# The last pair of experts, reordered: its G behind the w2 products of the pair ahead of it

## The chip, the cores and the metric

The kernel runs on one core of one Trainium2 chip. The metric is the device time of one execution in microseconds; the number compared is the median over the runs.

## The reference, cut to what matters

One residual block: two attention branches, a cross attention, a hierarchical mixture of experts and a final RMS norm, on 512 tokens of width 1024 in float32. Only the experts' part and the end bear on the change:

```python
h = h + hier_moe(rms_norm(h, ffn_norm), ...)      # 32 experts, each token goes to 2 of them
return rms_norm(h, final_norm)

def expert_block(tok, gte, e):                    # w1, w3: 1024 x 512; w2: 512 x 1024, per expert
    xb = x_pad[tok]
    hb = silu(xb @ w1[e]) * (xb @ w3[e])
    return (hb @ w2[e]) * gte
```

The rows of all blocks are then added to their tokens' rows.

## The kernel before, in words

Each expert takes one block of up to 64 tokens, and two experts make a pair: expert 2p sits on partitions 0 to 63 of every result and expert 2p + 1 on 64 to 127. There are 16 pairs, 0 to 15. (Blocks beyond these go through a loop at the end, which runs only where the count `over_i` is above zero.)

For one pair the weights come in six pieces c, each 1 MB for each of the two experts: 0 and 1 are the two halves of w1 (their products give G), 2 and 3 those of w3 (they give U), 4 and 5 those of w2. The list `SEQ_W` (line 569) says in which order the pieces are loaded and used. Before the change the order in step p is: G of pair p (0, 1), w2 of pair p - 1 (4, 5), U of pair p (2, 3). SyncE issues the loads in that order into nine slots of 16 KB per partition, taken round robin by `take_place` (line 585). A load waits until the products of the slot's last user are done; these are counted in the order of `SEQ_W` by the semaphore `e_wused`, and `both_used(p, c)` is the count at which piece c of pair p has been used. For most pairs a place holds two pieces of one expert, a load of 2 MB; in the first two and the last two pairs it holds one piece of both experts (`HALVED`, line 581), two loads of 1 MB.

Each engine has its own program, written out pair by pair, and the engines wait for each other by semaphores. Work on an engine is in the order of its program. For pair p:

- TensorE transposes the pair's rows (`transpose_rows`), computes G in PSUM bank 1 and U in bank 2 (`up`, line 1992), transposes the hidden tile Hs (`turn_hidden`, line 2032), multiplies it with w2 into banks 4 and 5 (`down`, line 2041), and spreads the result over the tokens by products with a selection matrix S (`combine`, line 2061; eight sums per pair, in two halves of four, `combine_half`).
- ScalarE computes the sigmoid of G (`sg`), copies the transposed hidden tile to SBUF (`hidden`, HT) and copies the w2 result to SBUF as its high part (`output`, Yh).
- VectorE computes `gg` = G times sigmoid, then Hs = gg times gate times U, the low part Yl of the w2 result (`rest`), the eight additions of the sums to the residual h (`add_half`), and S (`owned`).

The pairs overlap. Before the change TensorE's `body(p)` (line 2075) runs, for p = 1 to 14: the first half of G's first piece, the turn of pair p - 1's hidden tile, the rest of G, w2 of pair p - 1, the transposed rows of pair p + 1, U's first piece, four sums of pair p - 1, half of U's second piece, the other four sums, the rest of U. The last pair differs in its U: `last_up` computes it in two halves of 256 columns, each piece for the first 256 columns and then for the second, in the banks 2 and 0 (`U_BANK`), VectorE makes Hs in two halves, and `turn_last(half)` transposes each half as soon as it is there. Its order on TensorE before the change:

```python
last_up(2)
combine_half(p - 1, 0)
last_up(3)
turn_last(0)
pe.wait_ge(gg_done, p + 1)
combine_half(p - 1, 1)
turn_last(1)
return
```

Behind that, the sequencer of TensorE reads the count of overflow blocks (line 2126), and `down(15, 4)` and `down(15, 5)` follow. The second four sums of pair 14 use the banks 6, 3, 7 and 1 (`comb_bank`, line 614); bank 1 is that of G, hence the wait for `gg_done`. After the last w2 products come Yh, Yl, the eight sums of pair 15, the final norm tile by tile, and the output.

Of the kernel before, what the change touches and what calls it, by code (L numbers as in the profile page):

```python
# [41 lines left out]
def build(nc, x, mem, mix_norm, w_in, lam_q1, lam_k1, lam_q2, lam_k2, diff_subln, w_branch_a, w_branch_b,  # L42
# [525 lines left out]
    NPAIR = NE // 2  # L568
    SEQ_W = []
    for p in range(NPAIR + 1):  # L570
        for q, c in ((p, 0), (p, 1), (p - 1, 4), (p - 1, 5), (p, 2), (p, 3)):
            if 0 <= q < NPAIR:
                SEQ_W += [(2 * q, c), (2 * q + 1, c)]
    W_AT = {ec: n for n, ec in enumerate(SEQ_W)}

    def both_used(p, c):

        return W_AT[2 * p + 1, c] + 1
# [75 lines left out]
    with block:  # L654
# [182 lines left out]
        def _(act):  # L837
# [247 lines left out]
            def hidden(p):  # L1085
                act.wait_ge(turned, p + 1)
                if p:
                    act.wait_ge(e_wused, both_used(p - 1, 5))
                act.activation(HT[:, :, :], ps[3][:, :].rearrange("p (f n) -> p f n", n=P), ACT.Copy).then_inc(ht_kept, 1)  # L1089
# [21 lines left out]
            for p in range(NPAIR):  # L1111
                if p:
                    hidden(p - 1)
                act.wait_ge(e_wused, both_used(p, 1))
                if p:
                    act.wait_ge(gg_done, p)
                act.activation(sg[:, :], ps[1][:, :], ACT.Sigmoid).then_inc(sg_done, 1)  # L1117
                if p:
                    output(p - 1)
                if p == 0:  # L1120

                    act.wait_ge(slots_done, 1)
                    for k, bank in enumerate((3, 6)):
                        act.wait_ge(rows_made, k + 1)
                        act.activation(slot_row[:, k, :], ps[bank][:, :], ACT.Copy).then_inc(rows_spread, 1)
                if p + 1 < NPAIR:
                    rows_kept(p + 1)
# [37 lines left out]
        def _(dve):  # L1165
# [385 lines left out]
            def add_half(p, half):  # L1551
                for j in range(NC // 2 * half, NC // 2 * (half + 1)):
                    add_one(NC * p + j, *COMB[j], comb_bank(p, j))

            def body(p):

                dve.wait_ge(sg_done, p + 1)
                dve.tensor_tensor(gg[:, :], ps[1][:, :], sg[:, :], ALU.mult).then_inc(gg_done, 1)  # L1558
                if p:
                    rest(p - 1)  # L1560
                if p + 1 < NPAIR:
                    rows_kept(p + 1)
                if p:
                    add_half(p - 1, 0)
                    if p + 1 < NPAIR:
                        add_half(p - 1, 1)
                dve.wait_ge(gg_done, p + 1)
                if p:
                    dve.wait_ge(turned, p)
                if p < NPAIR - 1:  # L1570
                    dve.wait_ge(e_wused, both_used(p, 3))
                    dve.scalar_tensor_tensor(Hs[:, :], gg[:, :], pair_gates[:, p:p + 1], ps[2][:, :],
                                             ALU.mult, ALU.mult).then_inc(h_done, 1)
                else:
                    for half, bank in enumerate(U_BANK):
                        c = slice(DE // 2 * half, DE // 2 * half + DE // 2)
                        if half == 0:
                            dve.wait_ge(u_half, 1)
                        else:
                            dve.wait_ge(e_wused, both_used(p, 3))  # L1580
                        dve.scalar_tensor_tensor(Hs[:, c], gg[:, c], pair_gates[:, p:p + 1], ps[bank][:, 0:DE // 2],
                                                 ALU.mult, ALU.mult).then_inc(h_done, 1)
                if p == NPAIR - 1:
                    add_half(p - 1, 1)
                owned(p)

            rows_kept(0)
# [75 lines left out]
        def _(pe):  # L1663
# [328 lines left out]
            def up(p, c, ks=range(4)):  # L1992
                at_ = [PLACE[2 * p + m, c] for m in (0, 1)]
                for slot, _, upto in at_:
                    pe.wait_ge(e_loaded[slot], upto)
                for k in ks:
                    kk = 4 * (c % 2) + k
                    for m, (slot, first, _) in enumerate(at_):
                        rows = slice(BLK * m, BLK * m + BLK)
                        ins = pe.matmul(ps[1 + c // 2][rows, :], XT[p % 2][:, kk, rows], eraw[slot][:, first + 512 * k:first + 512 * k + 512],  # L2000
                                        start=(kk == 0), stop=(kk == KT - 1))
                        if k == 3:
                            ins.then_inc(e_wused, 1)

            def last_up(c):

                p = NPAIR - 1
                at_ = [PLACE[2 * p + m, c] for m in (0, 1)]
                for slot, _, upto in at_:
                    pe.wait_ge(e_loaded[slot], upto)  # L2010
                for half in (0, 1):
                    h0 = DE // 2 * half
                    for k in range(4):
                        kk = 4 * (c % 2) + k
                        for m, (slot, first, _) in enumerate(at_):
                            rows = slice(BLK * m, BLK * m + BLK)
                            ins = pe.matmul(ps[U_BANK[half]][rows, 0:DE // 2], XT[p % 2][:, kk, rows],
                                            eraw[slot][:, first + 512 * k + h0:first + 512 * k + h0 + DE // 2],
                                            start=(kk == 0), stop=(kk == KT - 1))
                            if k == 3 and half:  # L2020
                                ins.then_inc(e_wused, 1)
                            elif kk == KT - 1 and m:
                                ins.then_inc(u_half, 1)

            def turn_last(half):
                p = NPAIR - 1
                pe.wait_ge(h_done, p + half + 1)
                for ff in (2 * half, 2 * half + 1):
                    ins = pe.transpose(ps[U_BANK[half]][:, P * (ff % 2):P * (ff % 2) + P], Hs[:, hidden_tile(ff, p)], ident[:, :])
                ins.then_inc(turned, 1)  # L2030
# [36 lines left out]
            def combine_half(p, half):  # L2067
                pe.wait_ge(s_done, 2 * p + 2)
                pe.wait_ge(yl_kept, 2 * p + 2)
                for j in range(NC // 2 * half, NC // 2 * (half + 1)):  # L2070
                    if half and comb_bank(p, j) == COMB_BANK[j]:
                        pe.wait_ge(comb_added, NC * p + j - NC // 2 + 1)
                    combine(*COMB[j], comb_bank(p, j))

            def body(p):
                pe.wait_ge(xt_kept, 2 * p + 2)
                if p:
                    pe.wait_ge(gg_done, p)
                    up(p, 0, (0, 1))
                    turn_hidden(p - 1)  # L2080
                    up(p, 0, (2, 3))
                    up(p, 1)
                    down(p - 1, 4)
                    down(p - 1, 5)
                else:
                    up(p, 0)
                    up(p, 1)

                    pe.wait_ge(gate_tab, 1)
                    pair_table(ps[4][:, 0:NE // 2], one_lane, slice(0, P), by_gate)  # L2090
                    pe.matmul(ps[4][:, NE // 2:NE // 2 + 1], lane[:, :], ident[:, 0:1], start=True, stop=True).then_inc(gates_found, 1)

                    pe.wait_ge(diag_made, 1)
                    for k, bank in enumerate((3, 6)):
                        pe.matmul(ps[bank][:, :], ones_f[:, :], diag[:, TT * k:TT * (k + 1), :], start=True, stop=True).then_inc(rows_made, 1)
                if p + 1 < NPAIR:
                    transpose_rows(p + 1)
                if p:
                    pe.wait_ge(h_done, p)
                if p < NPAIR - 1:  # L2100
                    up(p, 2)
                else:
                    last_up(2)
                if p:
                    combine_half(p - 1, 0)
                if p == NPAIR - 1:
                    last_up(3)
                    turn_last(0)

                    pe.wait_ge(gg_done, p + 1)  # L2110
                    combine_half(p - 1, 1)
                    turn_last(1)
                    return
                up(p, 3, (0, 1))
                if p:
                    combine_half(p - 1, 1)
                up(p, 3, (2, 3))
# [83 lines left out]
```

## Time and profile before

| what | value |
|---|---|
| median of 3 runs | 1046.39 us (1045.94, 1046.39, 1049.58) |
| profiled execution, its own time | 1047.09 us |
| its span, first to last instruction | 1045.3 us |
| TensorE matmul busy | 994.6 us, 95% |
| VectorE, ScalarE, GpSimd busy | 503.6, 343.0, 43.0 us |
| HBM read | 259.60 MB |
| queue of SyncE's loads | 248.08 MB, 59.9% of the 16 DMA engines' span |

Times in the rows are microseconds from the first instruction of the span. PE is TensorE's products, PEld its weight loads, PEldq instructions of its sequencer alone, DVE VectorE, ACT ScalarE, SP SyncE, POOL GpSimd. L2000 is the line of `up`, L2017 of `last_up`, L2053 of `down`, L2064 and L2065 of `combine`, L2038 of `turn_hidden`, L2029 of `turn_last`. A float32 product shows as two matmul instructions, and matmuls are pipelined: the start of the next row says more than the end of a row.

### The profile page before, as it was taken

Reading aid. Unit: us, or ns where it says so; the run is one execution under the profiler, and the core shown is the slowest. Engines: PE = TensorE matmul, PEld = TensorE weight load, DVE = VectorE, ACT = ScalarE, POOL = GpSimd, SP = SyncE. Lnnn points to the kernel's source line nnn. Section 1 sums busy time; section 2 is a strip of 40 time slices with the busy share of each in tenths; the row PEclk is TensorE's granted clock in tenths of the full one; section 3 lists DMA queues with packets and bytes.
Section 4 is the critical chain, followed back from the end, with each engine's and each line's share of the span. In section 5 each row is a group of like instructions: output and inputs, shape, how many; then the busy total and the mean of one; then the engine's idle time right before and its main releaser. Section 6 shows DMA issues by size and latency. Waiting matters only on the chain.

```text
span 1045.3 us, 12622 instructions
## 1 busy us (share of the span) xinstructions
PE 994.6 (95%) x4909; PEld 623.8 (60%) x4909; DVE 503.6 (48%) x917; ACT 343.0 (33%) x685; POOL 43.0 (4%) x62
## 2 busy tenths in 40 slices
PE   7999999999999999999997999999999899898994
PEld 6778867766788889877785344443443333343342
DVE  5369799866467445433337333333332232333236
ACT  6342356567772345543324211111111110111113
POOL 1000000000000000000001100000000000000001
PEclk9999999999999999999998999999999999999997
DMA  8422312112113535421397999999999999999992
GB/s 238 131 82 81 114 47 82 41 41 81 41 41 121 205 103 179 158 81 45 102 359 295 385 429 425 426 427 427 426 426 426 429 427 425 426 426 424 421 415 116
DMA packets 65583, 260.72 MB, mean 249 GB/s; under 512 B 11457, under 2 KB 39154, under 8 KB 50930
## 3 DMA queue, kind: packets, MB, share of 16 engines
q1 hardware_dynamic: 61106, 248.08, 59.9%
q0 software_dynamic: 3392, 8.39, 2.1%
q10 hardware_dynamic: 1024, 3.41, 0.9%
q8 instruction: 41, 0.67, 0.3%
q14 instruction: 20, 0.16, 0.0%
HBM read 259.60 MB, written 4.19 MB: 252 GB/s over the span
## 4 chain that ended last, share of the span: by engine, by line
PE 76%; DMA 13%; DVE 5%; issue 3%; ACT 2%; SPq 0%; DVEq 0%; POOLq 0%; ACTq 0%
PE ps L2000 16%; PE ps L1680 12%; DMA eraw<-in_w 12%; PE ps L1682 12%; PE ps L1681 12%; PE ps L2053 8%; PE ps L2064 2%; PE ps L2065 2%; PE ps L1915 1%; PE ps L1937 1%; PE ps L1857 1%; PE ps L1865 1%; PE ps L1883 1%; DVE s L1298 1%; PE ps L1987 1%
## 5 line engine op out<-in xcount | busy, mean ns | idle before, releaser
L2000 PE MATMUL ps<-eraw,XT 128*64 128x512 f32 x992 | 226.1, 598 | 11.0 <-DMA eraw<-in_w 9.8
L1249 DVE TENSOR_TENSOR wlo<-raw,whi 128x2048 fp32r<-128x2048 f32 (+2 forms) x43 | 95.9, 2231 | 116.5 <-ACT whi L931 116.3
L2000 PEld LDWEIGHTS ps<-eraw,XT 128*64 128x64 f32 x992 | 67.2, 136 | 132.2 <-issue 127.9
L2053 PE MATMUL ps<-eraw,HT 128*64 128x512 f32 x512 | 112.9, 593 | 7.5 <-issue 7.5
L1549 DVE TENSOR_TENSOR h<-ps,h 128x512 f32<-128x512 f32 x128 | 79.4, 684 | 81.5 <-PE ps L2065 81.5
L1680 PE MATMUL ps<-xT_hi,whi 128*128 128x512 f32 (+1 forms) x256 | 104.8, 409 | 1.8 <-DVE xT_lo L1256 1.8
L1681 PE MATMUL ps<-xT_lo,whi 128*128 128x512 f32 (+1 forms) x256 | 100.6, 393 | 0.0
L1682 PE MATMUL ps<-xT_hi,wlo 128*128 128x512 f32 (+1 forms) x256 | 100.5, 392 | 0.0
L931 ACT ACTIVATE whi<-raw 128x2048 fp32r<-128x2048 f32 (+2 forms) x43 | 80.2, 1864 | 46.2 <-PE ps L1682 45.8
L2053 PEld LDWEIGHTS ps<-eraw,HT 128*64 128x64 f32 x512 | 38.7, 137 | 79.5 <-issue 78.9
L1089 ACT ACTIVATE HT<-ps 128x512 f32<-128x512 f32 x15 | 9.0, 597 | 196.0 <-PE ps L2038 196.0
L1541 DVE TENSOR_TENSOR Yl<-ps,Yh 128x512 fp32r<-128x512 f32 x32 | 22.1, 692 | 95.9 <-ACT Yh L1108 95.9
L1680 PEld LDWEIGHTS ps<-xT_hi,whi 128*128 128x128 f32 (+1 forms) x256 | 48.0, 188 | 26.9 <-issue 14.7
L1558 DVE TENSOR_TENSOR gg<-ps,sg 128x512 f32<-128x512 f32 x16 | 11.1, 692 | 97.0 <-ACT sg L1117 95.0
L1682 PEld LDWEIGHTS ps<-xT_hi,wlo 128*128 128x128 f32 (+1 forms) x256 | 48.1, 188 | 11.2
L2064 PE MATMUL ps<-Yh,S 128*128 128x512 f32 x128 | 53.7, 420 | 0.3 <-DVE Yl L1541 0.3
L1681 PEld LDWEIGHTS ps<-xT_lo,whi 128*128 128x128 f32 (+1 forms) x256 | 48.1, 188 | 9.4
L1108 ACT ACTIVATE Yh<-ps 128x512 fp32r<-128x512 f32 x32 | 19.1, 597 | 99.8 <-PE ps L2053 99.8
L2065 PE MATMUL ps<-Yl,S 128*128 128x512 f32 x128 | 50.3, 393 | 0.0
L2064 PEld LDWEIGHTS ps<-Yh,S 128*128 128x128 f32 x128 | 24.0, 187 | 28.9 <-issue 23.9
L1003 ACT ACTIVATE s<-s,nmax 128x128 f32<-128x128 f32 (+3 forms) x64 | 35.3, 559 | 3.7 <-DVE nmax L1300 3.7
L1117 ACT ACTIVATE sg<-ps 128x512 f32<-128x512 f32 x16 | 9.6, 597 | 77.0 <-PE ps L2000 77.0
(323 smaller groups left out, 1569.1 us busy)
## 6 DMA issues: line engine op xcount, KB each, us to landing
eraw<-in_w SPq DMA_DIRECT2D x74, 2048.0 KB, 28.1
eraw<-in_w SPq DMA_DIRECT2D x44, 1024.0 KB, 25.8
raw<-in_w_in SPq DMA_DIRECT2D x9, 1024.0 KB, 5.2
raw<-in_w_gate SPq DMA_DIRECT2D x8, 1024.0 KB, 5.4
raw<-in_w_ckv SPq DMA_DIRECT2D x8, 1024.0 KB, 5.3
raw<-in_w_out SPq DMA_DIRECT2D x4, 1024.0 KB, 5.1
raw<-in_w_cq SPq DMA_DIRECT2D x4, 1024.0 KB, 5.2
raw<-in_w_co SPq DMA_DIRECT2D x4, 1024.0 KB, 5.2
```

The lines of the kernel that those rows point to most:

```text
L931: act.activation(whi[n % 2][:, 0:w], raw[n % RING][:, 0:w], ACT.Copy).then_inc(w_hi, 1)
L1003: act.activation(b, b, ACT.Exp, bias=nmax[:, u % 3, m:m + 1], accum_out=ssum[:, u % 3, m:m + 1]).then_inc(exp_done, 1)
L1249: dve.tensor_tensor(wlo[n % 2][:, 0:w], raw[n % RING][:, 0:w], whi[n % 2][:, 0:w].bitcast(f32), ALU.subtract).then_inc(w_lo, 1)
L1541: dve.tensor_tensor(Yl[:, c], ps[4 + n][:, :], Yh[:, c].bitcast(f32), ALU.subtract).then_inc(yl_kept, 1)
L1549: dve.tensor_tensor(v, ps[bank][:, :], v, ALU.add).then_inc(comb_added, 1)
L1680: pe.matmul(o, ahi, bhi, start=start, stop=False)
L1681: pe.matmul(o, ahi, blo, start=False, stop=False)
L1682: return pe.matmul(o, alo, bhi, start=False, stop=stop)
L2000: ins = pe.matmul(ps[1 + c // 2][rows, :], XT[p % 2][:, kk, rows], eraw[slot][:, first + 512 * k:first + 512 * k + 512], start=(kk == 0), ...
L2053: ins = pe.matmul(ps[4 + n][rows, :], HT[:, ff, rows], eraw[slot][:, first + D * f + 512 * n:first + D * f + 512 * n + 512], start=(ff == ...
L2064: pe.matmul(o, S[:, P * t:P * t + P], Yh[:, c], start=True, stop=False)
L2065: pe.matmul(o, S[:, P * t:P * t + P], Yl[:, c], start=False, stop=True).then_inc(comb_made, 1)
```

## The change

The order of pieces for the last pair becomes: w2 of pair 14, G of pair 15, U of pair 15. The loads, the places in the slots and the counts of `e_wused` follow from that list. TensorE's program for the last pair follows it: the hidden tile of pair 14 is turned first, then come its w2 products, the first G piece, the first four sums of pair 14, the second G piece, the first U piece, the other four sums, the second U piece, and the two turns of the last hidden tile. ScalarE copies the w2 result of pair 14 ahead of the sigmoid of pair 15. VectorE takes the low part and the first four additions of pair 14 ahead of gg of pair 15, and the other four ahead of Hs of pair 15. The pairs 0 to 14 keep their steps.

```diff
@@ SEQ_W
-        for q, c in ((p, 0), (p, 1), (p - 1, 4), (p - 1, 5), (p, 2), (p, 3)):
+        order = [(p, 0), (p, 1), (p - 1, 4), (p - 1, 5), (p, 2), (p, 3)]
+        if p == NPAIR - 1:
+
+            order = order[2:4] + order[0:2] + order[4:]
+        for q, c in order:
@@ ScalarE
                     hidden(p - 1)
+                if p == NPAIR - 1:
+                    output(p - 1)
                 act.wait_ge(e_wused, both_used(p, 1))
...
-                if p:
+                if 0 < p < NPAIR - 1:
                     output(p - 1)
@@ VectorE
             def body(p):
+                if p == NPAIR - 1:
+                    rest(p - 1)
+                    add_half(p - 1, 0)
 
                 dve.wait_ge(sg_done, p + 1)
                 dve.tensor_tensor(gg[:, :], ps[1][:, :], sg[:, :], ALU.mult).then_inc(gg_done, 1)
-                if p:
+                if 0 < p < NPAIR - 1:
                     rest(p - 1)
                 if p + 1 < NPAIR:
                     rows_kept(p + 1)
-                if p:
-                    add_half(p - 1, 0)
-                    if p + 1 < NPAIR:
+                    if p:
+                        add_half(p - 1, 0)
                         add_half(p - 1, 1)
+                else:
+                    add_half(p - 1, 1)
...
-                if p == NPAIR - 1:
-                    add_half(p - 1, 1)
                 owned(p)
@@ TensorE
             def body(p):
                 pe.wait_ge(xt_kept, 2 * p + 2)
+                if p == NPAIR - 1:
+                    turn_hidden(p - 1)
+                    down(p - 1, 4)
+                    down(p - 1, 5)
+                    pe.wait_ge(gg_done, p)
+                    up(p, 0)
+                    combine_half(p - 1, 0)
+                    up(p, 1)
+                    pe.wait_ge(h_done, p)
+                    last_up(2)
+                    pe.wait_ge(gg_done, p + 1)
+                    combine_half(p - 1, 1)
+                    last_up(3)
+                    turn_last(0)
+                    turn_last(1)
+                    return
...
-                if p < NPAIR - 1:
-                    up(p, 2)
-                else:
-                    last_up(2)
+                up(p, 2)
                 if p:
                     combine_half(p - 1, 0)
-                if p == NPAIR - 1:
-                    last_up(3)
-                    turn_last(0)
-
-                    pe.wait_ge(gg_done, p + 1)
-                    combine_half(p - 1, 1)
-                    turn_last(1)
-                    return
```

## Rows read from the trace of the kernel before

**Rows 1.** The page: what HBM moved, in 40 slices of the span.
```profile
GB/s 238 131 82 81 114 47 82 41 41 81 41 41 121 205 103 179 158 81 45 102 359 295 385 429 425 426 427 427 426 426 426 429 427 425 426 426 424 421 415 116
```

**Rows 2.** Timeline, TensorE in pair 14: start, duration, instruction, [idle before, releaser].
```profile
953.10 3.65 PE L2000 MATMUL ps<-eraw,XT 128*64 128x512 f32 x16 [1.65 <-DMA eraw<-in_w]
...
973.45 7.09 PE L2053 MATMUL ps<-eraw,HT 128*64 128x512 f32 x32 [1.18 <-issue]
```

**Rows 3.** Timeline, TensorE from the end of pair 14's U on.
```profile
991.10 3.65 PE L2000 MATMUL ps<-eraw,XT 128*64 128x512 f32 x16
994.68 0.75 PE L2038 MATMUL ps<-ident,Hs 128*128 128x128 f32 x4
995.36 5.37 PE L2000 MATMUL ps<-eraw,XT 128*64 128x512 f32 x24
1000.56 7.04 PE L2053 MATMUL ps<-eraw,HT 128*64 128x512 f32 x32
1008.29 3.67 PE L2017 MATMUL ps<-eraw,XT 128*64 128x256 f32 x32 [0.69 <-DMA eraw<-in_w]
1011.89 0.50 PE L2064 MATMUL ps<-Yh,S 128*128 128x512 f32 x1
...
1013.93 3.67 PE L2017 MATMUL ps<-eraw,XT 128*64 128x256 f32 x32
1017.53 0.44 PE L2029 MATMUL ps<-ident,Hs 128*128 128x128 f32 x2
...
1019.98 7.09 PE L2053 MATMUL ps<-eraw,HT 128*64 128x512 f32 x32
```

**Rows 4.** The chain that ended last: start, duration, what.
```profile
981.46 26.69 DMA eraw<-in_w
```

**Rows 5.** Windows: length, busy per engine (count), PEclk, DMA share, GB/s.
```profile
1020.00:1025.00 5.00, 5.00 (x25) 1.77 (x26) 2.11 (x4) 0.39 (x1) 0.00 (x0) 1.00 0.31 126
```

**Rows 6.** The load issued at 956.7: duration in ns, start, time to landing.
```profile
L678 SPq DMA_DIRECT2D eraw<-in_w x1: 2137/2137/2137, 956.7 to 956.7; - x1
...
DMA to landing us min/median/max: 31.5/31.5/31.5
```

**Rows 7.** Timeline, VectorE around the last pair.
```profile
993.21 0.75 DVE L1572 SCALAR_TENSOR_TENSOR Hs<-gg,pair_gates,ps 128x512 f32<-128x512 f32 x1 [0.89 <-PE ps L2000]
...
1001.43 0.69 DVE L1558 TENSOR_TENSOR gg<-ps,sg 128x512 f32<-128x512 f32 x1 [6.29 <-ACT sg L1117]
...
1008.30 0.69 DVE L1541 TENSOR_TENSOR Yl<-ps,Yh 128x512 fp32r<-128x512 f32 x1 [0.99 <-ACT Yh L1108]
1012.66 2.48 DVE L1549 TENSOR_TENSOR h<-ps,h 128x512 f32<-128x512 f32 x4 [3.67 <-PE ps L2065]
1016.02 0.48 DVE L1581 SCALAR_TENSOR_TENSOR Hs<-gg,pair_gates,ps 128x256 f32<-128x256 f32 x1 [0.88 <-PE ps L2017]
1017.68 0.48 DVE L1581 SCALAR_TENSOR_TENSOR Hs<-gg,pair_gates,ps 128x256 f32<-128x256 f32 x1 [1.18 <-PE ps L2017]
```

**Rows 8.** Timeline, ScalarE: copy of the turned hidden tile, sigmoid of the last pair.
```profile
995.47 0.60 ACT L1089 ACTIVATE HT<-ps 128x512 f32<-128x512 f32 x1 [12.66 <-PE ps L2038]
1000.80 0.60 ACT L1117 ACTIVATE sg<-ps 128x512 f32<-128x512 f32 x1 [4.74 <-PE ps L2000]
```

**Rows 9.** TensorE's sequencer, by line from 991 on: durations in ns, first and last start.
```profile
L2126 PEldq TENSOR_LOAD <-over_i x1: 483/483/483, 1018.2 to 1018.2; - x1
...
L2047 PEldq EVENT_SEMAPHORE  x2: 51/946/1842, 996.4 to 1019.2; - x2
...
L2069 PEldq EVENT_SEMAPHORE  x2: 51/51/51, 1009.6 to 1016.6; - x2
```

**Rows 10.** Windows: busy of PE, PEld, DVE, ACT, POOL, then PEclk, DMA share, GB/s.
```profile
140.00:143.00 3.00, 0.96 (x8) 0.57 (x6) 2.79 (x11) 1.98 (x8) 0.00 (x0) 1.00 0.69 244
143.00:147.00 4.00, 4.00 (x13) 2.99 (x10) 3.79 (x12) 1.44 (x6) 0.00 (x0) 0.57 0.00 0
...
950.00:953.20 3.20, 1.55 (x12) 1.11 (x12) 1.35 (x3) 1.75 (x5) 0.95 (x1) 1.00 1.00 417
```

## The prediction

> **What bounds the kernel now.** I read the page first, then TensorE's timeline of the last three pairs, then the chain of waits, and last the sequencer's own instructions behind the last pair. The page's slices show the weight stream: from the 24th slice to the last but one HBM delivers 415 to 429 GB/s [rows 1]. So through most of the expert stage the transfers set the pace, and TensorE waits a little for them in every pair: 1.65 us before the first G products of pair 14, 1.18 us before the w2 products of pair 13 [rows 2]. (Pairs are counted from 0; 14 and 15 are the last two.)
>
> The end is another regime. Behind the wait at 973.45 TensorE's timeline has one more hole: 0.69 us before the first U products of pair 15, at 1008.29 [rows 3]. The chain puts it down to the load issued at 981.46, landed at 1008.15 [rows 4]. From there to the end of the last w2 products, at 1019.98 + 7.09, TensorE's rows name no hole [rows 3], and the last bytes move inside the window from 1020 to 1025 at a mean of 126 GB/s; at the stream's 420 that is about 1.5 us of traffic, a few more for the landing [rows 5]. So the stream has only 0.69 us in hand against TensorE at pair 15, and what follows is a serial list of TensorE work. The change matters only through this list: from 992.89 (the last U product of pair 14 issued: 991.10 plus half of the 3.58 us that its row lasts until the next begins) to 1019.98, the first w2 product of pair 15. That is 27.09 us, 0.69 of them a hole: 26.40 us of work [rows 3].
>
> **Loads.** The four pieces of w2 of pair 14 and the four of G of pair 15 change places in the queue; number, size and contiguous length stay. Every wait of the sync engine ahead of a load asks for a slot's last user; the swap fills slots 7, 8, 0 and 1, which no later load takes, so no wait of it changes. Landings by position stay: the one that was the first half of G of pair 15 and is now the first half of w2 of pair 14 lands 31.5 us after 956.7, at 988.2 [rows 6]; the next three follow in equal steps up to the U piece at 1008.15 [rows 4], some 5.0 us each: about 993, 998, 1003. Cost zero, and none of them is late in the sum below.
>
> **TensorE, front part.** Before, half of pair 15's first G products stood between the end of pair 14's U and the transposes of pair 14's hidden tile, and 24 products stood between the transposes and the w2 products. They covered a chain of three engines that now lies bare: VectorE's Hs starts at 993.21 and takes 0.75, to 993.96 [rows 7]; a hop of 0.05; the transposes take 0.75 [rows 3], to 994.76; ScalarE's copy HT starts 0.04 behind them, as now at 995.47 behind 994.68 + 0.75, and takes 0.60 [rows 8], to 995.40; then a hop and one or two waits of the sequencer, which I put at 0.25 together (rows below). The w2 products of pair 14 start at 995.65. Work in this stretch is only the transposes' 0.68 (994.68 to 995.36), so the new hole is 995.65 - 992.89 - 0.68 = **2.08 us**. Bounds: 1.8 without any hop, 2.4 with hops twice as long.
>
> **TensorE, middle.** w2 of pair 14, 7.04, to 1002.69; first G half, 3.58, to 1006.27; four sums, 2.04 as from 1011.89 to 1013.93, to 1008.31; second G half, 3.58, to 1011.89; first U half, 3.60, to 1015.49; four sums, to 1017.53; second U half, 3.60, to X = 1021.13 [rows 3]. The sums now part the two G halves, which costs a start more: 2 x 3.58 against the 1.79 + 5.20 of before, **+0.17**. The hole of 0.69 goes, since U starts 3.7 us after its landing: **-0.69**. The covers for the rest: the sums need Yl, ready about 1.4 us after the w2 products' end (1007.60 to 1008.30 + 0.69), under 3.58 of G. The last four sums need the bank of G, that is gg of pair 15: sigmoid 0.2 behind the G products, 0.60, then 0.69, some 1.6 us together [rows 7, 8], under 3.60 of U. ScalarE now copies Y before this sigmoid, and VectorE takes Yl and the first four additions (2.48) before gg; they end near 1009.5, ahead of 1011.9. The other four additions now come before Hs of pair 15 and end near 1019, before its first half is ready at X - 3.60 + 2.09 = 1019.6 (the 2.09 as from 1013.93 to 1016.02). All cost nothing; a late addition would delay Hs, by at most 2.48.
>
> **TensorE, end.** Before, the last four sums stood between the two last transposes and hid the wait for the second half of Hs. Now nothing stands there. That half starts 3.75 behind the start of the second U products (1013.93 to 1017.68) and takes 0.48 [rows 3, 7]: done at X + 0.63. Then comes a step that no engine row shows: in program order the sequencer reads a register (the count of overflow blocks, L2126) between the last transposes and the w2 products of pair 15. It began at 1018.2, when Hs had ended at 1017.68 + 0.48 = 1018.16, and a wait of the sequencer behind it (L2047) began at 1019.2 [rows 9]: 1.1 us from the end of Hs until the next product could be handed on. Before, the array still had the sums to run meanwhile, and that hid it. I take it that a wait holds the sequencer, since it also passed the wait at L2069 at 1016.6, just behind the first half of Hs, 1016.02 + 0.48 [rows 7, 9], while products issued earlier were still running. So the w2 products start at X + 0.63 + 1.10 = X + 1.73. Before, 1017.53 to 1019.98 went to two turns and the sums, 2.45; less 2.04 of sums leaves 0.41. The end costs 1.73 - 0.41 = **+1.32**. Bounds: 0.4, if the read is done while Hs is awaited, and 1.6, if the read does not start as promptly.
>
> The Trainium skill, "Advanced Engine Details and Errata", section Sequencer Loop, says that engine instructions are pushed into a queue and wait for their semaphores there, while others can be read behind them. By that the read would run ahead of the transposes' wait and cost nothing, and the sum would be the second rival's. The two coincidences in the rows speak against it for this engine.
>
> **The sum.** 2.08 + 0.17 - 0.69 + 1.32 = **+2.88 us**; the w2 products of pair 15 start at 1022.86. Their second half comes 3.5 later, past the last bytes [rows 5], and what follows (copies, sums, norm, output) has the same order as before. The profiled execution took 1047.09 (span 1045.3), so 1049.97 by its own time. It stands 0.70 above the median of the three runs, 1046.39; on that median the forecast is **1049.3**, slower by 0.28%. A change under 0.5% can hardly be told from none for this kernel, so my word for it is "the same", with the small shift to the slow side. With all bounds the sum lies between 1.7 and 3.6 us: 1048.1 to 1050.0, the likeliest case's own range.
>
> **Rivals.**
> 1. Loads late, not slower. If the stream ran behind TensorE, U of pair 15 would set the end in both kernels: before, 1019.98 + x for a landing later by x; after, 1008.29 + x + 3.60 + 2.04 + 3.60 + 1.73 = 1019.26 + x, once that exceeds 1022.86. It breaks even at x = 2.9 and is worth 0.7 from x = 3.6 on: 1045.7. For it: TensorE does wait for loads in every earlier pair. Against: in hand are 0.69 us, and the rate is even [rows 1]. Chance 0.07.
> 2. The register is read ahead. Then the end is X + 0.63 + 0.05 + 0.21 (one turn) = X + 0.89, the sum 2.04 us: 1048.4. Against it the two coincidences. Chance 0.15.
> 3. The clock falls, clearly slower. From 140 to 143 TensorE was busy for 0.96 us of 3, and from 143 to 147 it was granted 0.57 of its clock, that is some 3.4 us at 1.2 GHz in place of 2.4, 1.7 us lost. From 950 to 953.2 it was busy for 1.55 of 3.2 and kept 1.00 [rows 10]. The new front hole leaves the transposes' 0.75 and some 0.5 of products in 3. From the moment that the grant leaves 1.00 there, the price is due: 2.88 + 1.7, so 1051.0, and more if the low stretch lasts longer. Chance 0.10. My forecast being "the same", this is the case on its other side.
> The forecast keeps 0.68.
>
> **How the numbers follow.** Forecast and second rival (0.83) lie within 1048.1 to 1050.0; half a us to one us either way is for how far a median of some runs strays (the three shown lie 3.6 apart). The range 1046.8 to 1051.4 takes in the short form of the clock's fall and leaves out late loads and a long fall. Faster by over 0.5% (below 1041.2) no case gives: 0.02 for the unforeseen. Slower by over 0.5% (above 1051.6) needs the long fall of the clock or an unseen stall: 0.07. The rest, 0.91, is within 0.5%.
>
> **What would show it.** In TensorE's timeline: a hole of about 0.9 before the transposes L2038, put down to VectorE's Hs, another before the w2 products at 995.65; no DMA wait before L2017; the second L2029 late behind Hs, and the last w2 products at about 1022.9, with the read L2126 some 0.05 behind the second half of Hs. If the last w2 products start by 1020 the front hole was hidden; if the read stands before the end of Hs, the second rival holds; if the granted clock leaves 1.00 before 1030, the third. A DMA wait before L2017 would speak for the first. A span outside 1045.5 to 1049.5 would make the sum wrong.

## The result, and the profile after

The changed kernel takes 1051.02 us in the median of 9 runs, the kernel before 1046.82 (9 runs). The ratio is 1.0031, with an interval of 1.0022 to 1.0040: slower, by 2.3 to 4.2 us, and within the 0.5% that I had called the same. (The ratio is taken over the runs; the two medians alone lie 4.20 us apart, at the upper end of that interval.) The forecast was 1049.3. The profiled execution took 1051.45 us with a span of 1049.7, against 1047.09 and 1045.3. Span minus span is 4.4 us, 1.5 more than the sum of 2.88.

First TensorE's timeline after, as in [rows 2, 3] (start, duration, instruction, idle before and its releaser). L2008 is now `up`, L2046 `turn_hidden`, L2061 `down`, L2025 `last_up`, L2037 `turn_last`:

```profile
973.53 7.09 PE L2061 MATMUL ps<-eraw,HT 128*64 128x512 f32 x32 [1.17 <-issue]
...
991.17 1.94 PE L2008 MATMUL ps<-eraw,XT 128*64 128x512 f32 x8
994.13 0.72 PE L2046 MATMUL ps<-ident,Hs 128*128 128x128 f32 x4 [1.02 <-issue]
995.74 8.79 PE L2061 MATMUL ps<-eraw,HT 128*64 128x512 f32 x32 [0.89 <-ACT HT L1093]
1004.33 3.63 PE L2008 MATMUL ps<-eraw,XT 128*64 128x512 f32 x16
...
1013.42 3.62 PE L2025 MATMUL ps<-eraw,XT 128*64 128x256 f32 x32
...
1019.01 3.67 PE L2025 MATMUL ps<-eraw,XT 128*64 128x256 f32 x32
1022.61 0.44 PE L2037 MATMUL ps<-ident,Hs 128*128 128x128 f32 x2
1023.29 0.44 PE L2037 MATMUL ps<-ident,Hs 128*128 128x128 f32 x2 [0.24 <-DVE Hs L1591]
1024.36 7.09 PE L2061 MATMUL ps<-eraw,HT 128*64 128x512 f32 x32 [0.64 <-ACT HT L1099]
```

The two holes stand where the prediction put them. The turn starts at 994.13 and pair 14's w2 products at 995.74, 0.09 behind the forecast's 995.65, as everything here is 0.08 later (973.53 for 973.45). The DMA hole ahead of `last_up` is gone. The last w2 products start 1.75 behind the end of the second U products (1022.61 to 1024.36; forecast 1.73). New is that the w2 products of pair 14 need 8.59 us to the next row (995.74 to 1004.33), where they needed some 7 (7.04 in [rows 3]). The windows around them say why (busy of PE, PEld, DVE, ACT, POOL, then PEclk, DMA share, GB/s):

```profile
993.00:996.10 3.10, 1.19 (x8) 0.79 (x8) 1.90 (x3) 0.60 (x1) 0.00 (x0) 1.00 1.01 420
996.10:999.60 3.50, 3.50 (x10) 1.20 (x8) 0.00 (x0) 0.00 (x0) 0.00 (x0) 0.51 1.02 424
999.60:1004.00 4.40, 4.40 (x24) 1.83 (x22) 0.47 (x1) 0.60 (x1) 0.00 (x0) 1.00 1.01 421
```

Behind the front hole TensorE was granted half its clock, 1.2 GHz in place of 2.4, for 3.5 us, in which 10 matmul instructions ran (18 in the same length in e0, below). That is the third rival.

The chain of waits shows the front hole (start, duration, what). It puts the first link down to "issue" only; VectorE's row, shown behind it, says that Hs of pair 14 ended at 993.28 + 0.75 = 994.03, 0.10 ahead of the turn. The sequencer's row and VectorE's last Hs show the end: the register read L2139 begins at 1023.3, as Hs has ended at 1022.75 + 0.48 = 1023.23.

```profile
993.11 1.02 issue
994.13 0.74 PE ps L2046 x4
994.87 0.02 issue
994.89 0.61 ACT HT L1093
995.50 0.25 issue
```

```profile
993.28 0.75 DVE L1582 SCALAR_TENSOR_TENSOR Hs<-gg,pair_gates,ps 128x512 f32<-128x512 f32 x1 [0.89 <-PE ps L2008]
```

```profile
L2139 PEldq TENSOR_LOAD <-over_i x1: 487/487/487, 1023.3 to 1023.3; - x1
```

```profile
1022.75 0.48 DVE L1591 SCALAR_TENSOR_TENSOR Hs<-gg,pair_gates,ps 128x256 f32<-128x256 f32 x1 [1.17 <-PE ps L2025]
```

### The profile page after: what moved, and what is told of

It reads as the page before. It is cut to its first block, busy times and chain, and to the rows that moved or that the text cites. A ratio compares the mean times of both kernels' runs of the same rounds, so it can differ in the third digit from the quotient of the medians.

```text
span 1049.7 us, 12620 instructions
## 1 busy us (share of the span) xinstructions
PE 996.4 (95%) x4909; PEld 624.9 (60%) x4909; DVE 503.6 (48%) x917; ACT 342.8 (33%) x685; POOL 42.9 (4%) x62
## 4 chain that ended last, share of the span: by engine, by line
PE 78%; DMA 10%; DVE 5%; issue 3%; ACT 2%; SPq 0%; DVEq 0%; POOLq 0%; ACTq 0%
PE ps L2008 17%; PE ps L1688 12%; PE ps L1690 12%; PE ps L1689 12%; DMA eraw<-in_w 9%; PE ps L2061 9%; PE ps L2072 3%; PE ps L2073 2%; PE ps L1923 1%; PE ps L1945 1%; PE ps L1865 1%; PE ps L1873 1%; PE ps L1995 1%; PE ps L1891 1%; DVE s L1304 1%
## 5 line engine op out<-in xcount | busy, mean ns | idle before, releaser
L2008 PE MATMUL ps<-eraw,XT 128*64 128x512 f32 x992 | 226.1, 598 | 10.8 <-DMA eraw<-in_w 9.6
L2008 PEld LDWEIGHTS ps<-eraw,XT 128*64 128x64 f32 x992 | 67.5, 136 | 131.8 <-issue 127.6
L2061 PE MATMUL ps<-eraw,HT 128*64 128x512 f32 x512 | 114.7, 601 | 9.8 <-issue 8.3
L2061 PEld LDWEIGHTS ps<-eraw,HT 128*64 128x64 f32 x512 | 40.1, 138 | 81.7 <-issue 81.7
```

Of the source, the lines that this page charges most:

```text
L2061: ins = pe.matmul(ps[4 + n][rows, :], HT[:, ff, rows], eraw[slot][:, first + D * f + 512 * n:first + D * f + 512 * n + 512], start=(ff == ...
```

## The experiments

The start of the whole stage differs by some us from execution to execution, so beside the median I read one stretch in every profile: from the start of pair 13's w2 products, the last of the waits that all versions share, to the start of pair 15's. Before it is 1019.98 - 973.45 = 46.53 us.

| kernel | stretch, us | median (runs) | ratio to before, interval | executions with a mean granted clock of 0.989 or less |
|---|---|---|---|---|
| changed | 50.83 | 1051.02 (9) | 1.0031, 1.0022 to 1.0040 | 4 of 9 |
| e0_after | 49.14 | 1051.02 (6) | 1.0034, 1.0022 to 1.0046 | 3 of 6 |
| e1_front | 49.87 | 1050.63 (6) | 1.0032, 1.0020 to 1.0044 | 1 of 6 |
| e2_end | 49.29 | 1049.67 (11) | 1.0014, 1.0005 to 1.0023 | 6 of 11 |
| e3_read | 48.51 | 1050.04 (11) | 1.0027, 1.0018 to 1.0036 | 6 of 11 |
| e5_fill | 49.16 | 1049.54 (11) | 1.0022, 1.0013 to 1.0031 | 0 of 11 |
| e6_front_loads | 47.11 | 1047.75 (11) | 1.0005, 0.9995 to 1.0014 | 1 of 11 |
| e7_both | 45.89 | 1046.66 (11) | 0.9994, 0.9985 to 1.0003 | 0 of 11 |

The kernel before had medians of 1047.34 beside e0 to e3 (23 runs, 5 of them with a mean clock of 0.989 or less) and 1046.95 beside e5 to e7, which ran later and on another chip (27 runs, 4 of them). So a low mean is only a hint of a fall behind the front hole: the clock also falls elsewhere in the program, from 564 to 567 to 0.50 in all nine profiles, and e1's profiled execution has a mean of 0.989 without a fall there. For the profiled executions the granted clock from 985 to 1025 decides: it is 0.96 in the changed kernel and in e2, and 1.00 in the kernel before and in the six others.

**e0_after: the changed kernel again.** No edit.

> The changed kernel once more, as the yardstick for its variants. My theory: a bare front hole of 2.1 us (the turn of pair 14's hidden tile), an end dearer by 1.3 us (the last two transposes and the register read lie bare), 0.69 us won back, and in some executions a fall of TensorE's clock behind the front hole, worth 1.6 us. So two groups of times, some 2.9 and some 4.4 us over the kernel before, and in a profile of the upper group the w2 products of pair 14 last 8.6 us, of the lower 7.04. Rival: the two groups come from the weight stream (a late load); then the upper group's profile shows a DMA wait on TensorE behind pair 13 that the lower one lacks.

This profile caught an execution without the fall. TensorE's timeline:

```profile
972.96 7.09 PE L2061 MATMUL ps<-eraw,HT 128*64 128x512 f32 x32 [1.17 <-issue]
...
990.62 1.94 PE L2008 MATMUL ps<-eraw,XT 128*64 128x512 f32 x8
993.58 0.72 PE L2046 MATMUL ps<-ident,Hs 128*128 128x128 f32 x4 [1.02 <-issue]
995.18 7.09 PE L2061 MATMUL ps<-eraw,HT 128*64 128x512 f32 x32 [0.88 <-ACT HT L1093]
1002.07 3.63 PE L2008 MATMUL ps<-eraw,XT 128*64 128x512 f32 x16
...
1020.35 0.44 PE L2037 MATMUL ps<-ident,Hs 128*128 128x128 f32 x2
...
1022.10 7.09 PE L2061 MATMUL ps<-eraw,HT 128*64 128x512 f32 x32 [0.63 <-ACT HT L1099]
```

And the window over its front hole, with the one behind it:

```profile
992.40:995.50 3.10, 1.20 (x8) 0.79 (x8) 1.90 (x3) 0.60 (x1) 0.00 (x0) 1.00 1.02 423
995.50:999.00 3.50, 3.50 (x18) 1.38 (x16) 0.00 (x0) 0.00 (x0) 0.00 (x0) 1.00 1.01 421
```

The same hole, the same 1.20 us of work in 3.10, and the clock stays at 1.00; w2 takes 6.89 to the next row. From 49.14 to the 50.83 of the first profile it is 1.69 us, which is the difference of the two w2 stretches (8.59 - 6.89 = 1.70). So these two executions differ by the fall and by nothing else in this stretch; there is no DMA wait in either. The rival with a late load is out for them. The times don't part cleanly into two groups, as I had expected: they lie between 1049.1 and 1052.4 without a clear gap, since the start of the stage varies too.

**e1_front: the first G piece ahead again.** In the list of pieces and in TensorE's program of the last pair:

```diff
-            order = order[2:4] + order[0:2] + order[4:]
+            order = order[0:1] + order[2:4] + order[1:2] + order[4:]
...
-                    turn_hidden(p - 1)
+                    pe.wait_ge(gg_done, p)
+                    up(p, 0, (0, 1))
+                    turn_hidden(p - 1)
+                    up(p, 0, (2, 3))
                     down(p - 1, 4)
                     down(p - 1, 5)
-                    pe.wait_ge(gg_done, p)
-                    up(p, 0)
-                    combine_half(p - 1, 0)
                     up(p, 1)
+                    combine_half(p - 1, 0)
```

> Only the front hole is covered: the first G piece of pair 15 goes back ahead of the w2 products of pair 14 (in loads and products), half of it ahead of the turn of the hidden tile and half behind; the end stays as changed. My theory: no idle before the turn L2046 and before the w2 products, no fall of the clock, one group of times, 0.6 to 0.9 us over the kernel before (end +1.3, one more start +0.1, DMA hole -0.69). Rival, that the clock falls for the end's idle or that the stream makes the groups: still two groups some 1.6 to 2 us apart.

A miss of mine in the edit: places are given out by whole G and whole w2, so only the products changed their order and the loads kept that of the kernel before. TensorE's timeline shows what that costs:

```profile
1000.30 3.65 PE L2061 MATMUL ps<-eraw,HT 128*64 128x512 f32 x16 [0.98 <-DMA eraw<-in_w]
1005.28 3.65 PE L2061 MATMUL ps<-eraw,HT 128*64 128x512 f32 x16 [1.32 <-DMA eraw<-in_w]
```

The w2 products wait twice for their loads. It is no test of the clock; it shows that w2 can't be moved ahead of the second G piece here without its loads: 2.30 us of waits.

**e6_front_loads: the same with the loads moved too.** In addition to e1:

```diff
     for e, c in SEQ_W:
-        if e % 2 or c % 2:
+        if e % 2:
+            continue
+        if (e // 2, c // 2) == (NPAIR - 1, 0):
+            take_place([(e, c, 1, 0), (e + 1, c, 1, WCH)])
+            continue
+        if c % 2:
             continue
```

> As e1, with the loads in the order of the products as well: first G piece of pair 15, w2 of pair 14, second G piece. In e1 the loads kept the old order, because places are given out by whole G and w2, and the w2 products waited for them. My theory: no DMA wait on TensorE behind pair 13 but one below 0.5 us, no front hole, no fall of the clock; from the start of pair 13's w2 products to that of pair 15's some 47.1 us (46.53 before, end +1.3, DMA hole -0.7 to -0.8), so the time 0.4 to 0.8 us over the kernel before. Rival, that the order of loads costs by itself (other rows of HBM, another slot): a DMA wait of 0.5 us or more stays.

Measured: TensorE's timeline has no idle time ahead of the turn (994.97), of w2 (997.42) or of U (1009.86).

```profile
973.74 7.09 PE L2066 MATMUL ps<-eraw,HT 128*64 128x512 f32 x32 [1.29 <-issue]
...
994.97 0.75 PE L2051 MATMUL ps<-ident,Hs 128*128 128x128 f32 x4
...
997.42 7.04 PE L2066 MATMUL ps<-eraw,HT 128*64 128x512 f32 x32
...
1009.86 3.67 PE L2030 MATMUL ps<-eraw,XT 128*64 128x256 f32 x32
...
1020.85 7.09 PE L2066 MATMUL ps<-eraw,HT 128*64 128x512 f32 x32 [0.63 <-ACT HT L1104]
```

The stretch is 47.11, as expected, and the median 0.80 above the kernel before. The front hole costs 49.14 - 47.11 = 2.03 us without the fall. The order of loads shows no price of its own.

**e5_fill: the front hole filled with idle products.**

```diff
                 if p == NPAIR - 1:
+                    for _ in range(2):
+                        pe.matmul(ps[0][:, 0:256], ident[:, :], gain_o[:, 0:256], start=True, stop=True)
                     turn_hidden(p - 1)
+                    for _ in range(2):
+                        pe.matmul(ps[0][:, 0:256], ident[:, :], gain_o[:, 0:256], start=True, stop=True)
                     down(p - 1, 4)
```

> The changed kernel with its front hole filled: two idle products (identity by a constant, into a bank that nothing reads) ahead of the turn of pair 14's hidden tile and two behind it, each two matmuls of 256 columns, some 0.43 us, so that they end before the turn and before the w2 products could start. The hole in the useful work stays, the array's idleness goes. My theory: the clock falls because of the idle front hole, so here it doesn't in any execution; from the start of pair 13's w2 products to that of pair 15's it takes some 49.1 us, as in the changed kernel's profile without a fall (972.96 to 1022.10), and the median is about 1.5 us below the upper group, 2.5 to 3 us over the kernel before. Rival, that the fall has another cause (the w2 products' own pattern, the end, what came earlier): falls stay, w2 of pair 14 at 8.6 us in some profiles, and the spread of the times stays as it was.

TensorE's timeline, and the window over the filled hole:

```profile
990.97 1.94 PE L2008 MATMUL ps<-eraw,XT 128*64 128x512 f32 x8
992.83 1.13 PE L2087 MATMUL ps<-gain_o,ident 128*128 128x256 f32 x4
993.88 0.75 PE L2046 MATMUL ps<-ident,Hs 128*128 128x128 f32 x4
994.46 1.03 PE L2090 MATMUL ps<-gain_o,ident 128*128 128x256 f32 x4
995.51 7.09 PE L2061 MATMUL ps<-eraw,HT 128*64 128x512 f32 x32
```

```profile
992.80:995.90 3.10, 3.08 (x16) 2.07 (x16) 1.90 (x3) 0.60 (x1) 0.00 (x0) 1.00 1.01 423
```

The useful work starts where it did (w2 4.54 us behind the last U products' start, against 4.56 in e0), the stretch is 49.16, and no execution of 11 has a mean clock of 0.989 or less. The median is 1049.54, 2.6 above the kernel before beside it, close to the 2.61 of e0 without the fall. Taken together: with the bare front hole (changed, e0, e2, e3) 19 of 37 executions show the lower mean clock, with the hole filled or covered (e5, e6, e7) 1 of 33. The variants of the two groups ran on different chips, but the kernel before, measured beside both, shows it in 5 of 23 and 4 of 27, so the chip alone does not explain it. The profiles agree: a fall in two of the four with the bare hole, in none of the five without. I take the idle front hole for the cause of the fall; the count rests on means over whole executions, and e5 has one profile. By the ratios alone (1.0022 against 1.0031 and 1.0034, with overlapping intervals) e5 can't be told from the changed kernel.

**e2_end: the last four sums of pair 14 between the two last turns again.**

```diff
-                    pe.wait_ge(gg_done, p + 1)
-                    combine_half(p - 1, 1)
                     last_up(3)
                     turn_last(0)
+                    pe.wait_ge(gg_done, p + 1)
+                    combine_half(p - 1, 1)
                     turn_last(1)
```

(On VectorE `add_half(p - 1, 1)` goes behind Hs again.)

> Only the end is covered again: the second four sums of pair 14 go back between the two last transposes, and their additions behind Hs, as before the change; the front stays as changed. My theory: the end's 1.32 us go, front hole and clock stay, so two groups, some 1.5 and some 3.1 us over the kernel before. Rival, that the end's price is not in the last transposes and the register read but in the additions ahead of Hs or elsewhere: less than 0.5 us gained on the changed kernel.

The profile is one with the fall. TensorE's timeline at the end:

```profile
1020.12 0.44 PE L2037 MATMUL ps<-ident,Hs 128*128 128x128 f32 x2
...
1022.25 0.38 PE L2037 MATMUL ps<-ident,Hs 128*128 128x128 f32 x2
1022.56 7.09 PE L2061 MATMUL ps<-eraw,HT 128*64 128x512 f32 x32
```

From the end of U to the last w2 products 2.44 us, sums included, and no hole, as in [rows 3]. The stretch is 49.29 against the 50.83 of the changed kernel with the fall: 1.54 gained, where 1.32 was expected. Some 0.14 of the difference is that U now runs in one piece: 7.01 us (1013.11 to 1020.12) in place of 3.55 + 3.60 in the changed kernel. The ratio falls from 1.0034 to 1.0014, 2.1 us, with intervals that just touch.

**e3_read: the register read earlier.**

```diff
             for p in range(NPAIR):
+                if p == NPAIR - 1:
+                    n_over = pe.value_load(over_i[0:1, 0:1], min_val=0, max_val=MAX_OVER)
                 body(p)
-            n_over = pe.value_load(over_i[0:1, 0:1], min_val=0, max_val=MAX_OVER)
```

> The changed kernel, but TensorE's sequencer reads the register (count of overflow blocks) ahead of the last pair's first step, where the array has work, in place of between the last transposes and the last w2 products. My theory, that a wait holds the sequencer and the read stands bare behind it: the last w2 products start about 0.9 us behind the end of the second U products in place of 1.75, and the time falls by 0.8 us against the changed kernel in each of its groups. Rival, that instructions with waits are queued and the read runs ahead of them: no change against the changed kernel.

The profile is one without the fall. The sequencer's row, then TensorE's timeline at the end:

```profile
L2139 PEldq TENSOR_LOAD <-over_i x1: 482/482/482, 989.8 to 989.8; - x1
```

```profile
1021.63 0.44 PE L2037 MATMUL ps<-ident,Hs 128*128 128x128 f32 x2
1022.31 0.44 PE L2037 MATMUL ps<-ident,Hs 128*128 128x128 f32 x2 [0.24 <-DVE Hs L1591]
1022.74 7.09 PE L2061 MATMUL ps<-eraw,HT 128*64 128x512 f32 x32
```

And ScalarE's copy of the second half:

```profile
1022.78 0.38 ACT L1099 ACTIVATE HT<-ps 128x256 f32<-128x256 f32 x1 [0.29 <-PE ps L2037]
```

The last w2 products start 1.11 behind the end of U in place of 1.75: 0.64 gained, and the stretch says 49.14 - 48.51 = 0.63. I had expected 0.8; the waits of the sequencer behind the read stay. The changed kernel's row put the idle time down to this second copy of HT ([0.64 <-ACT HT L1099]); here the products start at 1022.74, ahead of it, so the copy was not what held them. The rival (no change) is out in the profile; the ratios alone, 1.0027 against 1.0034, don't show it. The Trainium skill's section Sequencer Loop of "Advanced Engine Details and Errata", read as I did in the prediction, doesn't fit this engine and this pair of instructions: in all eight profiles in which the read stands behind the wait for Hs, the kernel before among them, it starts within 0.1 us of the end of Hs, and moving it ahead of the wait pays.

**e7_both: front and end covered, loads moved.** The edits of e6 and e2.

> Front and end covered, loads in the order of the products: e6 with the second four sums of pair 14 between the last two transposes again. My theory: all that is left of the change is the DMA hole that it fills, so some 45.8 us from the start of pair 13's w2 products to that of pair 15's and 0.5 to 0.8 us below the kernel before, which is hardly told from no change. Rival, that moving the sums or the loads has a price of its own: 46.5 us or more, no faster than before.

TensorE's timeline:

```profile
972.91 7.09 PE L2066 MATMUL ps<-eraw,HT 128*64 128x512 f32 x32 [1.30 <-issue]
...
1018.80 3.65 PE L2066 MATMUL ps<-eraw,HT 128*64 128x512 f32 x16
1022.73 3.65 PE L2066 MATMUL ps<-eraw,HT 128*64 128x512 f32 x16 [0.28 <-DMA eraw<-in_w]
```

The stretch is 45.89, 0.64 below the kernel before: the DMA hole of [rows 3] is used up. But part of it comes back at once as a wait for the last load, 0.28, ahead of the second half of w2: now the stream does set the end. The median is 0.29 below the kernel before, the ratio 0.9994 with 1 inside its interval. By the ratios to the kernel before (0.9994 against 1.0031 and 1.0034) it is some 4 us faster than the changed kernel, and it can't be told from the kernel before. No order tested here does better.

## Why the prediction was right or wrong

- Direction and size were right for the change as a list of work. In e0, without the fall, the stretch grew by 49.14 - 46.53 = 2.61; the sum was 2.88. Its upper bound was added up wrongly: 2.4 + 0.17 - 0.69 + 1.6 is 3.5, not 3.6.
- Front hole, forecast 2.08: 995.18 - (990.62 + 1.79) - 0.68 = 2.09 in e0, by e6 2.03. Right, link by link.
- End, forecast 1.32: 1.75 - 0.41 = 1.34 in e0, 1.54 by e2. Right, and the register read behind the wait is shown by e3 (0.64 of it).
- The DMA hole, -0.69, was sized too small: the row's idle time counts from the modelled end of the last product. By starts the w2 products take 6.89 to the next row (e0), so the hole before was some 1008.29 - 1000.56 - 6.89 = 0.84. The extra start, +0.17, hardly shows: 2.09 + 1.34 - 0.84 leaves 0.02 of the 2.61. These two make up the difference between 2.88 and 2.61.
- Loads, additions and the copies of Y at nothing: right; no wait for them appears on TensorE, and e7 with the moved loads and early first sums is not slower than the kernel before.
- The clock is the step that I weighed wrongly. The third rival had the place, the cause and the price (1.7 us; 1051.0) and got a chance of 0.10. It came in about half of the executions with the bare hole, as far as their mean clocks tell. The likeliest case's own range, 1048.1 to 1050.0, missed the median, 1051.02, and the profiled span, 1049.7, lies outside the 1045.5 to 1049.5 that I had named as a sign against the sum: it holds the fall, and e0's span without it is 1047.4. The stated range, 1046.8 to 1051.4, takes the median in because it was drawn to hold the short form of this rival.
- That the median falls on the third rival's 1051.0 is partly luck. That figure is one execution with the fall, counted from 1046.39; the median is one of a mixture, its own execution has a mean clock of 0.990, and the kernel before had a median of 1046.82 over its nine runs, 0.43 higher.
- [rows 10] could not carry the chance. I had set 1.25 us of work in 3 beside one stretch that was followed by a fall (0.96 in 3) and one that was not (1.55 in 3.2), from one profile, and gave no further reason for 0.10. The profile of e3, whose program is the same up to there, has the first of these stretches with the same work and no fall behind it; in seven of the nine profiles a fall follows there, in e1 and e3 none:

```profile
140.00:143.00 3.00, 0.95 (x8) 0.61 (x6) 2.79 (x11) 1.94 (x8) 0.00 (x0) 1.00 0.71 251
143.00:147.00 4.00, 4.00 (x23) 2.91 (x19) 3.79 (x12) 1.91 (x9) 0.00 (x0) 1.00 0.00 0
```

- The second rival (register read ahead) is refuted by e3, the first (late loads) by the profiles: no DMA wait on TensorE behind pair 13's w2 products in any version with the load order of the change. Not settled is what decides in one execution of this kernel for the fall and in the next against it, with 1.19 and 1.20 us of work in the same 3.10: no row here shows a difference.

## What to carry to other kernels

Work between a producer and its transposition is a cover even where it looks like mere order: before moving it, follow the bare chain engine by engine, and count what the sequencer itself does behind a wait, such as a register read. A hole opened in front of a long run of products had a second price here, the clock, paid in some executions and not in others; look at several executions' mean clock before reading one profile. Where such a hole can't be covered, idle products into a free bank are worth a try: here they delayed nothing, and no execution of 11 showed the low mean clock. And check that the loads follow a reorder of products: in e1 they did not, and the products waited for them.

## What the runs showed of the hardware that I had not expected

Two executions of the same program with the same idle stretch (1.02 and 0.88 or 0.89 us, transposes of 0.72 between) went on at 2.4 GHz in one and at 1.2 GHz for 3.5 us in the other. The same holds for the stretch from 140 to 143, with 0.96 and 0.95 us of work in 3: a fall behind it in the kernel before, none in e3. With four idle products in the front hole, 2.2 us of TensorE's rows, the one profile keeps 2.4 GHz, and neither the turn nor the w2 products start later. And TensorE's sequencer took the wait for Hs in program order: the register read behind it (0.49 us) began only when Hs had ended, and moving the read ahead of the wait gained 0.64 us.
